# A sixth place for expert weights, made of the shared expert's gate and up buffers, in a transformer block with 64 routed experts

**Profile.** One profiled execution on the slowest core, in us unless ns is written; L12 is line 12 of the kernel. 1 busy time (PEld: TensorE's weight loads), 2 busy tenths in 40 slices (PEclk: granted clock), 3 DMA queues, 4 the chain that ended last, 5 costly groups with the idle time before them and its releaser, 6 DMA issues.

```text
span 838.0 us, 13130 instructions
## 1 busy us (share of the span) xinstructions
PE 761.7 (91%) x5402; PEld 531.8 (63%) x5402; DVE 333.2 (40%) x516; ACT 241.1 (29%) x356; POOL 65.8 (8%) x42
## 2 busy tenths in 40 slices
PE   3999999999999998699779999999999999698673
PEld 3999988898999996475434544545545455445341
DVE  6555848647557776822111221221222222011004
ACT  4245538676563422311111111111111111011000
POOL 0010003001444181000000000000000000000000
PEclk9999999999999999989989999999999999899787
DMA  9975453452434348999999999999999999999993
GB/s 341 300 250 163 141 181 106 137 180 84 155 115 151 103 149 354 421 352 381 421 410 423 421 421 421 422 422 421 422 422 420 422 419 422 407 423 409 421 404 131
DMA packets 59185, 263.35 MB, mean 314 GB/s; under 512 B 9216, under 2 KB 10112, under 8 KB 34560
## 3 DMA queue, kind: packets, MB, share of 16 engines
q1 hardware_dynamic: 53504, 257.60, 78.3%
q10 hardware_dynamic: 5632, 5.03, 2.1%
HBM read 260.52 MB, written 2.10 MB: 313 GB/s over the span
## 4 chain that ended last, share of the span: by engine, by line
PE 70%; DMA 11%; DVE 9%; ACT 3%; issue 3%; SPq 2%; POOL 1%; DVEq 0%; ACTq 0%
PE ps L1012 20%; PE ps L620 12%; PE ps L1121 10%; PE ps L991 6%; DMA gu<-in_w_e_up 5%; PE ps L1022 4%; DMA dn<-in_w_e_down 4%; PE ps L610 3%; PE ps L866 3%; DMA gu<-in_w_e_gate 2%; PE ps L596 2%; SPq L461 2%; PE ps L776 1%; DVE wlo L1521 1%; ACT whi L1181 1%
## 5 line engine op out<-in xcount | busy, mean ns | idle before, releaser
L1012 PE MATMUL ps<-gu,xg 128*32 128x256 f32 (+3 forms) x1556 | 196.8, 492 | 26.2 <-DMA gu<-in_w_e_gate 14.4
L1012 PEld LDWEIGHTS ps<-gu,xg 128*32 128x32 f32 (+1 forms) x1556 | 83.8, 130 | 141.6 <-issue 127.6
L620 PE MATMUL ps<-aT,whi 128*128 128x256 f32 x736 | 137.3, 285 | 2.0 <-DVE wlo L1521 2.0
L1521 DVE TENSOR_TENSOR wlo<-rawL,whi 128x2048 fp32r<-128x2048 f32 x43 | 99.6, 2320 | 48.0 <-ACT whi L1181 47.9
L620 PEld LDWEIGHTS ps<-aT,whi 128*128 128x128 f32 x736 | 116.1, 192 | 3.4 <-DVE wlo L1521 2.2
L620 PE MATMUL ps<-aT,wlo 128*128 128x256 f32 x368 | 104.1, 283 | 0.0
L1121 PE MATMUL ps<-dn,hidT 128*64 128x512 f32 (+1 forms) x536 | 98.0, 621 | 4.5 <-DMA dn<-in_w_e_down 4.0
L1980 DVE SCALAR_TENSOR_TENSOR hid<-ps,small,sil 128x256 f32<-128x256 f32 x26 | 12.6, 484 | 214.6 <-ACT sil L1432 214.6
L1181 ACT CAST whi<-rawL 128x2048 fp32r<-128x2048 f32 x43 | 81.8, 1909 | 40.6 <-DMA rawL<-in_w_in 22.2
L1432 ACT ACTIVATE sil<-ps 128x256 f32<-128x256 f32 x26 | 10.0, 385 | 222.7 <-PE ps L1012 222.7
L620 PEld LDWEIGHTS ps<-aT,wlo 128*128 128x128 f32 x368 | 70.6, 192 | 0.0
(11 more groups left out here) (268 smaller groups left out, 842.8 us busy)
## 6 DMA issues: line engine op xcount, KB each, us to landing
gu<-in_w_e_up SPq DMA_DIRECT2D x63, 1024.0 KB, 18.0
gu<-in_w_e_gate SPq DMA_DIRECT2D x61, 1024.0 KB, 14.0
dn<-in_w_e_down SPq DMA_DIRECT2D x59, 1024.0 KB, 16.2
rawL<-in_w_in SPq DMA_DIRECT2D x36, 512.0 KB, 6.2
rawL<-in_w_gate SPq DMA_DIRECT2D x32, 512.0 KB, 4.4
rawL<-in_w_out SPq DMA_DIRECT2D x8, 512.0 KB, 4.4
dn<-in_w_e_down SPq DMA_DIRECT2D x8, 512.0 KB, 14.7
rawL<-in_w_br_diff SPq DMA_DIRECT2D x4, 512.0 KB, 4.0
```

The costliest lines, as they stand in the source:

```text
L620: last = mm(ps[:, bank, off:off + TOKENS], wv[w][:, k, c0:c0 + P], aT[:, a, 4 * half + k, :], start=first, stop=half == 1 and k == 3 and ( ...
L1012: last = mm(ps[c:c + w, G_BANK, to].rearrange("p (j c) -> p j c", j=len(matrices)), xg[r // 2][:, k, (r % 2) * P + c:(r % 2) * P + c + w], ...
L1521: V.tensor_tensor(wlo[:, n % 3], rawL[:, n % 3], whi[:, n % 3].bitcast(F32), ALU.subtract).then_inc(S["lo_done"], 1)
```

**Timings so far.**

| what | value |
|---|---|
| median of 3 runs | 841.11 us (839.4 to 841.5) |
| profiled execution | 840.22 us, span 838.0 us |
| mean granted TensorE clock | 0.968 |
| TensorE busy | 761.7 us (91%) |
| VectorE, ScalarE busy | 333.2 us (40%), 241.1 us (29%) |
| read from memory | 260.52 MB, 313 GB/s over the span |
| largest groups | gate and up products 196.8 us, down products 98.0 us |
| chain that ended last | TensorE 70%, DMA 11%, VectorE 9%, ScalarE 3% |

**Reference program.**

```python
# 256 tokens, D_MODEL 1024, 64 experts of hidden width 256, top 8, one shared expert
for l in range(DEPTH):                                     # DEPTH is 1
    m = mixer(h, ...)                                      # four token mixers, gates, output projection
    h = layer_norm(ALPHA * h + m, ln1_g[l], ln1_b[l])
    f = moe(h, w_router[l], router_bias[l], w_e_gate[l], w_e_up[l], w_e_down[l],
            w_s_gate[l], w_s_up[l], w_s_down[l])
    h = layer_norm(ALPHA * h + f, ln2_g[l], ln2_b[l])

def moe(h, ...):
    scores = sigmoid(xt @ w_router)                        # then group-limited top 8: combine[n, e]
    hid = silu(einsum('nd,edh->neh', xb, w_e_gate)) * einsum('nd,edh->neh', xb, w_e_up)
    hid = hid * cb[..., None]
    routed = einsum('neh,ehd->nd', hid, w_e_down)          # all 64 experts, weighted by combine
    shared = (silu(xt @ w_s_gate) * (xt @ w_s_up)) @ w_s_down
    return routed + shared
```

**Patch.** Six experts are fixed instead of four, and step 2 is now a PAIR of fixed experts 4 and 5, whose weights lie in two places of their own (`gu_ahead[0]`, `gu_ahead[1]`). The QUAD steps of the early part become steps 3 and 4 and use the four ring places; the number of steps of each kind stays. One of the two places lies where the shared gate and up weights were; these move to a region of their own, are fetched during the mixer (at block 20), and when all shared gate and up products are done this region takes the second of the two places. The shared products of the second 128 tokens move from the place after step 22 into the router's chain, in pieces. The third gather of the first step and the ordering of the numbers and weights (`put_in_order`) move behind the first half of the gate products. Cut to its core:

```diff
-FIXED = 4
+FIXED = 6
...
-AHEAD = 3
+AHEAD = 2
+FIRST_QUAD = AHEAD + 1
+LOOP_FROM = 4
 G_BANK, X_BANK, Y_BANK = 4, 5, 6
+SHARED_BANK = 3
...
-    if q >= LAST_WIDE or 2 <= q < 2 + EARLY:
+    if q >= LAST_WIDE or FIRST_QUAD <= q < FIRST_QUAD + EARLY:
         return QUAD
...
-    return [i for i in range(q) if kind_of(i) == QUAD or i % 2 == k]
+    return [i for i in range(q) if i != AHEAD and (kind_of(i) == QUAD or i % 2 == k)]
...
-        if q < 2:
+        if q <= AHEAD:
             rank += [2 * q, 2 * q + 1]
             cap += [64, 64]
...
-    ws_gu = m.at(r_c, "ws_gu", [P, 2, KD, HID])
...
-    gu_ahead = m.new("gu_ahead", [P, 2, KD, HID])
-    dn_ahead = m.at(r_a + 8 * KB, "dn_ahead", [P, 2, D])
+    r_low = m.region(16 * KB)
+    gu_ahead = [m.at(r, f"gu_ahead{x}", [P, 2, KD, HID]) for x, r in enumerate((r_c, r_low))]
+    dn_ahead = [m.at(r, f"dn_ahead{x}", [P, 2, D]) for x, r in enumerate((r_a + 8 * KB, r_a))]
+    ws_gu = m.at(r_low, "ws_gu", [P, 2, KD, HID])
...
-        if kind != QUAD:
-            return [(gu[r % 2][x], dn[r % 2][x]) for x in range(2)]
-        own = [(gu[k][x], dn[k][x]) for k in range(2) for x in range(2)]
-        return [(gu_ahead, dn_ahead)] + own[1:] if q == AHEAD else own
+        if kind == QUAD:
+            return [(gu[k][x], dn[k][x]) for k in range(2) for x in range(2)]
+        if q == AHEAD:
+            return [(gu_ahead[x], dn_ahead[x]) for x in range(2)]
+        return [(gu[r % 2][x], dn[r % 2][x]) for x in range(2)]
...
+            if n == 20:
+                for j, name in enumerate(("w_s_gate", "w_s_up")):
+                    sp.dma_start(ws_gu[:, j].rearrange("p k c -> p (k c)"),
+                                 A[name][0].rearrange("(p k) c -> p (k c)", k=KD)).then_inc(S["ws_gu_landed"], 16)
...
-        def load_ahead():
-
-            who = expert_at(first_place(AHEAD))
+        def load_ahead(x):
+
+            who = slice(2 * AHEAD + x, 2 * AHEAD + x + 1)
             for j, name in enumerate(("w_e_gate", "w_e_up")):
-                sp.dma_start(gu_ahead[:, j].rearrange("p k c -> p (k c)"),
+                sp.dma_start(gu_ahead[x][:, j].rearrange("p k c -> p (k c)"),
                              A[name][0, who].rearrange("a (p k) c -> p (a k c)", k=KD)).then_inc(S[("ahead_gate", "ahead_up")[j]], 16)
-            sp.dma_start(dn_ahead[:].rearrange("p j c -> p (j c)"),
+            sp.dma_start(dn_ahead[x][:].rearrange("p j c -> p (j c)"),
                          A["w_e_down"][0, who].rearrange("a (p j) c -> p (a j c)", j=2)).then_inc(S["ahead_dn"], 16)
...
-                for n, k in ((q - 1, q % 2), (q, 1 - q % 2)):
+                for n, k in ((1, 0), (2, 1)) if q == FIRST_QUAD else ((q - 1, q % 2), (q, 1 - q % 2)):
                     for h in range(2):
-                        if (q, k, h) == (2, 0, 0):
+                        if (q, k, h) == (FIRST_QUAD, 0, 0):
                             sp.wait_ge(S["gate_half"], 1)
                             for x in range(2):
...
-        def load_fixed(q):
+        def load_fixed(q, experts):
             for h in range(2):
-                for x in range(2):
+                for x in experts:
                     load_matrix(slice(2 * q + x, 2 * q + x + 1), q, x, h)
-            for x in range(2):
+            for x in experts:
                 load_down(slice(2 * q + x, 2 * q + x + 1), q, x)


+        load_fixed(0, (1,))
+        sp.wait_ge(S["lo_done"], NM)
+        load_fixed(0, (0,))
+        sp.wait_ge(S["pe_used"], NM)
+        load_fixed(1, (0, 1))
         sp.wait_ge(S["br_read"], 12)
-        for j, name in enumerate(("w_s_gate", "w_s_up")):
-            sp.dma_start(ws_gu[:, j].rearrange("p k c -> p (k c)"),
-                         A[name][0].rearrange("(p k) c -> p (k c)", k=KD)).then_inc(S["ws_gu_landed"], 16)
-        sp.wait_ge(S["lo_done"], NM)
-        load_fixed(0)
-        sp.wait_ge(S["pe_used"], NM)
-        load_fixed(1)
+        load_ahead(0)
+        sp.wait_ge(S["sh_gate_up"], 2)
+        load_ahead(1)
         sp.wait_ge(S["order_ready"], 1)
-        load_ahead()
-        for q in range(2, 2 + EARLY):
+        for q in range(FIRST_QUAD, FIRST_QUAD + EARLY):
             load_quad(q)
-        for q in range(2 + EARLY, 4 + EARLY):
+        for q in range(FIRST_QUAD + EARLY, 2 * LOOP_FROM):
             load_pair(users(q, q % 2)[-1] + 1, q % 2, first_place(q))
         sp.dma_start(ws_dn[:].rearrange("p j c -> p (j c)"),
                      A["w_s_down"][0].rearrange("(p j) c -> p (j c)", j=2)).then_inc(S["ws_dn_landed"], 16)
-        with sp.Fori(2 + EARLY // 2, LAST_PAIR // 2) as i:
+        with sp.Fori(LOOP_FROM, LAST_PAIR // 2) as i:
             for k in range(2):
                 load_pair(i * 2 + (k - 1), k, i * 4 + (2 * k + 2 * EARLY))
...
         turn(zz, 0, S["h_ready"], S["h_turned"], NT)
         pe.wait_ge(S["h1T_act"], 1)
         pe.wait_ge(S["ws_gu_landed"], 32)
-        shared_gate_up(0, X_BANK, range(0, 3))
+        shared_gate_up(0, X_BANK, range(0, 4))
         turn(zz, 1, S["h_ready"], S["h_turned"], NT)
+        shared_gate_up(0, X_BANK, range(4, 5))
         pe.wait_ge(S["router_landed"], 80)
         pe.wait_ge(S["h1T_act"], NT)
         pe.wait_ge(S["h1T_dve"], 1)
...
-        shared_gate_up(0, X_BANK, range(3, KD)).then_inc(S["sh_gate_up"], 1)
+        shared_gate_up(0, X_BANK, range(5, KD)).then_inc(S["sh_gate_up"], 1)
+        pe.wait_ge(S["out_read"], NT)
+        shared_gate_up(1, SHARED_BANK, range(0, 4))
...
         pe.wait_ge(S["mask_ready"], 1)
-        pe.wait_ge(S["out_read"], NT)
...
+        shared_gate_up(1, SHARED_BANK, range(4, 6))
...
         def put_in_order():
-            pe.wait_ge(S["perm_ready"], 1)
+            pe.wait_ge(S["order_ready"], 1)
             pe.wait_ge(S["by_expert_ready"], 1)
             for a in range(2):
                 for t in range(NT):
-                    mm(ps[:, 2 + a, t * 64:(t + 1) * 64], by_expert[0:64, a, t], perm[0:64], start=True, stop=True)
+                    mm(ps[:, (2, 0)[a], t * 64:(t + 1) * 64], by_expert[0:64, a, t], perm[0:64], start=True, stop=True)
             mm(ps[0:1, 2, 320:384], count_col, perm[0:64], start=True, stop=True).then_inc(S["placed"], 1)

         def shared_expert():

-            shared_gate_up(1, G_BANK, range(KD)).then_inc(S["sh_gate_up"], 1)
             pe.wait_ge(S["y_lo"], 2 * SHARED_AFTER + 2)
             for t in range(NT):
...
-                pe.wait_ge(S["ahead_gate"], 16)
+                pe.wait_ge(S["ahead_gate"], 32)
             if first:
                 gate_up(r, kind, from_slots, (0,), range(4)).then_inc(S["gate_half"], 1)
             elif kind == QUAD:
                 gate_up(r, kind, from_slots, (0,), range(KD)).then_inc(gu_used[0], 1)
             if first:
+                gather(0, 2, FIRST_BANKS[2])
+                put_in_order()
+                pe.wait_ge(S["sh_hid"], 1)
                 gather(0, 3, FIRST_BANKS[3])
                 pe.wait_ge(S["wc_lo"], 1)
                 sum_weights(0, 0, PAIR).then_inc(S["weights_summed"], 1)
...
                     pe.wait_ge(S["place_read"], 1)
+                    pe.wait_ge(S["sh_hid"], 2)
...
                 pe.wait_ge(dn_landed[k], n)
             if isinstance(q, int) and q == AHEAD:
-                pe.wait_ge(S["ahead_dn"], 16)
+                pe.wait_ge(S["ahead_dn"], 32)
...
         turn_by_expert()
-        pe.wait_ge(S["sh_hid"], 1)
-        gather(0, 2, FIRST_BANKS[2])
-        put_in_order()
+        shared_gate_up(1, SHARED_BANK, range(6, KD)).then_inc(S["sh_gate_up"], 1)

         step(0, 0, fills_of(0), first=True)
         for q in range(1, PEELED):
@@ -1157,6 +1171,9 @@
...
             act.wait_ge(S["placed"], 1)
-            nc.scalar.copy(wc[:, :, :, 0], ps[:, 3, 0:128].rearrange("p (t e) -> p t e", t=NT)).then_inc(S["wc_hi"], 1)
+            nc.scalar.copy(wc[:, :, :, 0], ps[:, 0, 0:128].rearrange("p (t e) -> p t e", t=NT)).then_inc(S["wc_hi"], 1)
...
         def shared_expert():
-            act.wait_ge(S["sh_gate_up"], 2)
-            A_(sil[:, 1], ps[:, G_BANK, 0:HID], ACT.Silu).then_inc(S["sh_silu"], 1)
             dense_copy(S["sh_turned"], S["sh_hidT"], 1)
...
         fill_high(1, 0, 0, FIRST_BANKS[0])
         by_expert_copy()
+        act.wait_ge(S["sh_gate_up"], 2)
+        A_(sil[:, 0], ps[:, SHARED_BANK, 0:HID], ACT.Silu).then_inc(S["sh_silu"], 1)
         fill_high(3, 0, 2, FIRST_BANKS[2])
         weights_high()
+        act.wait_ge(S["sh_hid"], 2)
         step(0, 0, first=True)
...
+            if isinstance(g, int) and kind_of(2 * g) != kind_of(2 * g + 1):
+                for q in (2 * g, 2 * g + 1):
+                    n = experts_of(q)
+                    half = to[:, :, (q % 2) * P:(q % 2 + 1) * P].rearrange("p t (e s) -> p t e s", e=n)
+                    pl = place[:, :, first_place(q):first_place(q) + n]
+                    last = V.tensor_tensor(half, slot_row[:, 0:P // n].unsqueeze(1).unsqueeze(1).to_broadcast([P, NT, n, P // n]),
```

(33 more changed lines are left out.)

**After the run.** Run time stayed within half a per cent, up by 0.29%.

| | before | after |
|---|---|---|
| median | 838.84 us (20 runs, 835.99 to 842.93) | 841.19 us (20 runs, 839.49 to 845.58) |
| ratio | | 1.0029, 95% interval 1.0016 to 1.0042 |
| profiled execution | 840.22 us, span 838.0 | 845.58 us, span 843.4 |
| mean granted clock | 0.968 | 0.964 |
| TensorE busy | 761.7 us | 761.2 us |

The change makes the kernel 0.29% slower, 2.4 us by the medians. The profiled execution before, too, lies 1.4 us above its median.

A forecast was written before the change was run, and what follows sets the result against it. The prediction took the weight stream, not TensorE, as the bound from about 387 us: 3.1 MB behind at 417 us, 7.4 us, less 1.3 us given back, gives +6.1 us and 847 us, range 842.5 to 850.5.

The forecast's parts named there:

- the sum: End of the kernel: stream 3.1 MB behind at 417 us, 7.4 us, less 1.3 us given back, +6.1 us.
- the stream and not TensorE sets the end: From about 387 us to the last expert the weight stream, at 415 to 422 GB/s, is the bound.
- The prediction's rival: Two-expert steps, 15.1 to 15.4 us each, set the pace: about 838 us; chance of within 0.3% 0.14.
- the sixth place makes a gap until the first four-expert step's gates are used: Early expert steps: nothing to fetch until gates free at 415.5, first bytes 417 us, ten experts (31.5 MB) landed.
- the last four shared matmuls and the reordering hold the first step back by 2.5 us: Router's chain: four shared matmuls (1.8 us) and reordering behind the first gate products delay the first step, 2.5 us.
- the shared products leaving the late step give back 1.3 us: Late step: 7.2 us of shared products leave, where the stream lost 408 against 422 over 40 us: 1.3 us.
- the mixer loses little by the earlier shared fetch: During the mixer: fetching 2.1 MB of shared weights there costs the mixer little; no size given.

The follow-up runs named there:

- the second comparison: The changed kernel timed again without an edit, beside the kernel before: 841.53 us against 838.64, ratio 1.0042 (1.0023 to 1.0061).

**Why the prediction had the way right and the size wrong.**

The prediction said 847 us, 842.5 to 850.5; the time is 841.19, 2.4 us above before where 6.1 were forecast. Of the miss in absolute time, 2.3 us are the starting point: the time before was 841.11 over three runs and is 838.84 over twenty. Of the other 3.7 us, 2.5 are one term of the sum.

The main cause of the slower time is a gap in the weight stream. The third step computes the fixed pair of experts 4 and 5 from places that are not refilled. Once the tenth expert has landed, nothing can be fetched until the first four-expert step has used its gate matrices and frees their places. In a second profile of the change the stream moves 355 GB/s from 390 to 404 us and 104 from 404 to 417, against 424 and 423 before: 12 us lost, of which 4 us remain at 417 us, as the change had moved more until then. With the same six fixed experts and the same places, but the pair computed behind the two early four-expert steps, the gap is gone and the kernel takes 830.43 us, 8.2 us less than before and 11.1 less than the change.

Point by point:

- That the stream and not TensorE sets the end: right, though not for the reason that TensorE waits everywhere. In the kernel before, the two-expert steps from 455 us on follow each other every 15.10 us without a wait, beside a stream of 421 GB/s; it is the late four-expert steps that wait for weights (7.45 us at 719.94). Two kernels show that the end goes by the stream: one has only the shared products and the reordering moved, the other is the change with its pair behind the four-expert steps. They enter the sixth step at 453.07 and 453.31 us and have the same TensorE work behind it, but the second has moved 2.9 MB more up to 417 us, 6.9 us of stream, and takes 7.7 us less (830.43 against 838.15). The prediction's rival, that the two-expert steps set the pace and the change takes 838 us, falls by this.
- That the sixth place makes a gap until the first four-expert step's gates are used, with ten experts landed: right; 13 us after 404 us at 104 GB/s.
- That the last four shared matmuls and the reordering hold the first step back by 2.5 us: this is the step that failed; they held it back by nothing. With the shared products and the reordering moved alone, in the kernel before, the second step started at 377.90 us (378.64 before) and the kernel took 838.15 us against 838.64. In a second profile of the change it started at 378.13. In the first it started at 380.98, but there eight shared matmuls right behind the mixer took 6.76 us (3.70 in the second profile), at a granted clock of 0.67; none of the other five profiles with moved products has a start that late. The sum added the new matmuls at the duration that shared matmuls have before and took the other rows of the chain as fixed; they were not. Before, TensorE waits 1.66 and 1.69 us, the granted clock is 0.57 from 354 to 362 us and eight gather matmuls take 2.07 us; with TensorE's waits filled it is 1.00 and they take 1.21, 2.4 us less over three gathers. In the kernel before, eight matmuls that nobody reads, put into two of these waits, made it 1.6 us faster (837.33 against 838.92, ratio 0.9955 to 0.9996). The Trainium skill, "TensorE: Matmul & The Clock Gate", section "What's actually happening", says that the default state is the throttled one, 1.2 GHz, and that activity releases it to 2.4; the 0.57 after two waits and the 1.00 without them agree.
- With that term at zero the gate places come free at 413 us (412.30 in the second profile) and the stream starts at about 414.5. Before had 22.0 MB at 387 us, and 27.5 us more at 0.42 MB each make 33.6 MB; the change has ten experts, 31.5 MB, and is 2.1 MB or 5 us behind (4.0 us by the average GB/s up to 417 us, 223 and 219). Less the 1.3 us that the sum gave back this leaves 3.7 us; measured are 2.4 and, in the second comparison, 2.9.
- That the shared products leaving the late step give back 1.3 us: in the first profile of the change nothing of it is seen (408 GB/s from 720 to 760 us, as before), in the second 415 GB/s, 0.7 us. This term was not tested alone. Another 0.7 us that the sum did not have came back from 417 to 460 us, where before moves 416 GB/s and the second profile of the change 423.
- That the mixer loses little by the earlier shared fetch: right. The mixer's last matmul ends at 332.06 us before and at 332.77 and 331.99 in the two profiles of the change, and fetching late again inside the change gave 841.23 us against 841.53.

The shared weights fetched during the mixer are 2.1 MB, 5 us of stream. That head start is worth nothing in the change, since the gap swallows it; without the gap the same fetch is worth 2.9 us (830.43 against 833.28 us, on two chips; 2.7 by the distances to the kernel before). The Trainium skill, "Perfetto Trace Analysis", section "Optimization Strategies", gives as the general goal to keep the matmul engine as busy as can be. Here the measurement decides otherwise: from 404 to 417 us TensorE is busy for all 13 us of the change and for 10.4 of before, and it is in this stretch that the change loses its time.

What stays open: the last 0.8 to 1.3 us between the corrected sum and the medians; the 0.7 us from 417 to 460 us may be a part of it. Single executions of one kernel differ by 6 to 7 us, and two profiles of the change have their mixer's end 0.8 us apart, so no pair of profiles settles it.

**What to carry to other kernels.**

Where a stream of weights is the bound, another place is worth only what the stream can go on doing with it: a step on places that are not refilled belongs where the stream is behind and TensorE waits, not where the stream waits for TensorE. Price a reordering by asking, for each moment, which buffer comes free next and whether the queue still holds work until then. And when work is put into TensorE's waits, read the granted clock of the rows behind them first: where it is low those rows can get shorter (2.07 to 1.21 us here), and the added work may cost nothing.

**What the runs showed of the hardware.**

- Filling two waits of 1.7 us with 1.8 us of matmuls each paid for itself: the gathers behind them fell from 2.07 to about 1.21 us, and the kernel before became 1.6 us faster by work that is thrown away (ratio 0.9975, 0.9955 to 0.9996).
- Where the clock falls is not the same in each execution of one kernel: in the first profile of the change eight shared matmuls took 6.76 us, in the second 3.70, and the two executions ended 4.3 us apart (845.58 and 841.29).
- The stream runs at 421 GB/s on average from 460 to 720 us, and at up to 424 in shorter stretches, with one core at work. The Trainium skill, "DMA: Bandwidth & Descriptors", section "Where 436 GB/s comes from", puts the fabric's ceiling at 435 GB/s; the trace stays 3% below it. The same section says that for transfers between the chip's memory and SBUF a limit of about 358 GB/s per core binds; this trace, with one core at work, is above that, and here the measurement decides.
